# One DMA each way for the relay of the 16x16 base blocks, with a mask on VectorE in place of zeroed tiles

## The chip, the cores and the metric

The kernel runs on the 8 cores of one Trainium2 chip. Every core runs the same program on its own half of one of four sequences; the cores exchange nothing. The time is device microseconds of the slowest core, from one execution of the program. Lower is better.

## The reference, cut to what matters

One layer of a hybrid block: a gated short convolution and a gated delta rule side by side, an output projection, a gated FFN and a final norm. Model width 1024, 8192 tokens per sequence, four heads of 128. The part that the change touches is the triangular solve of the delta rule:

```python
k_beta = k * beta[..., None]
lower = jnp.where(strict, jnp.einsum('bhncd,bhnsd->bhncs', k_beta, k) * decay, 0.0)
tri = lower + jnp.eye(CHUNK, dtype=f32)
rhs = jnp.concatenate([v * beta[..., None], k_beta * jnp.exp(g)[..., None]], axis=-1)
sol = lax.linalg.triangular_solve(tri, rhs, left_side=True, lower=True, unit_diagonal=True)
...
v_new = u_c - jnp.einsum('bhck,bhkv->bhcv', w_c, state)
o_c = jnp.einsum('bhck,bhkv->bhcv', q_c, state) + jnp.einsum('bhcs,bhsv->bhcv', attn_c, v_new)
state = state * jnp.exp(gl_c)[..., None, None] + jnp.einsum('bhck,bhcv->bhkv', k_c, v_new)
```

The kernel works with chunks of 128 tokens, and inverts the 128x128 triangular matrix of each chunk and head.

## The kernel before, in words

**Tiling.** A block is 512 tokens, which is 4 chunks c of 128 tokens with 4 heads each, so 16 matrices ("lanes") of 128x128. Blocks 0 to 7 are the prefix: only the state of the delta rule is carried through them. Blocks 8 to 15 are the core's own, with the full computation and the output. `full(b)` is true for these.

**The inverse.** For each lane the matrix M (`M_dve`, made in `decay`) is cut into eight diagonal 16x16 blocks. These 8 x 16 = 128 base blocks are inverted on VectorE with one block per partition (`lane`, five steps, L1395 to L1445). To get from the layout with a row of M per partition to the layout with a base block per partition, and back, the data makes a trip through DRAM. This trip is the relay:

- `decay` on SyncE (L955) stores M of one chunk to `M_dr`, four stores per block.
- `lane_in` (L964) loads the diagonal blocks from `M_dr` into `lane_M`, as 8 DMAs of 16 partitions, each with 16 x 16 pieces of 32 bytes.
- `lane` computes the inverses and ends with `lane_T` (L1445).
- `lane_out` (L972) stores `lane_T` to `lane_dr`, one DMA of 64 KB.
- `lane_T` (L978) loads the inverses from `lane_dr` onto the diagonal of the tile `T`, again as 8 DMAs of 8 KB.

The rest of `T` must be zero for this. It is cleared once in the setup, and in each chunk by VectorE right after its last use (L1460, in `merge_y` of level 6).

**After the relay.** `base(b, c)` on VectorE waits for `T_in` and transposes T of the chunk into Q (L1451). `merge_y` on TensorE (L716) multiplies M with T, and at level 4 it waits for `T_in` too. VectorE applies a mask to the result (L1457), `merge_t` (L727, L734) makes the 32x32 inverses from it, and levels 5 and 6 go on to 64 and 128. Then come the steps of the state, `st_p` to `st_o`.

**What sets the order.** One list of steps, written out by `order()`, is walked by each engine's program, and every engine takes the steps that concern it. `weave` mixes lists by relative position; `("gap",)` entries only hold a place. `chunk_steps` gives the relay's list: 5 gaps, 5 `lane` steps, `lane_out`, 2 gaps, `lane_T`, then 6 or 4 gaps. The work that is woven with it is the projections of the block (prefix, block 8) or the FFN of the block before (blocks 9 to 15). An engine does its steps strictly in this order, so a wait of SyncE, VectorE or TensorE holds back all that stands behind it.

**SyncE's other DMAs.** All weights of the own blocks come through a ring of four 1 MB slots (`weights`, L892), the inputs through `x_load` (L949), and in the prefix 2 MB pieces of `w_ada` (`ada_load`, L911) and the scaled copies of two weights (`fold`, L931 and L936). They share one queue with the relay.

Of the kernel before, what the change touches and what calls it, by code (L numbers as in the profile page):

```python
# [7 lines left out]
BF = mybir.dt.bfloat16  # L8
# [63 lines left out]
def emit(nblk_own, nblk_pre, known, counts):  # L72
# [27 lines left out]
    dtb_d = din("dtb_bc", [P, 4])  # L100
    cmask_d = din("cmask", [P, 5, P])
    sel_d = din("sel", [48, 16, P])
# [6 lines left out]
    wdn_bf = nc.dram_tensor("wdn_bf", [HID, D], BF, kind="Internal").ap()  # L109
    M_dr = [nc.dram_tensor("m_dr%d" % i, [P, 2048], BF, kind="Internal").ap() for i in range(2)]  # L110
    lane_dr = nc.dram_tensor("lane_dr", [P, 256], BF, kind="Internal").ap()
# [5 lines left out]
    with ExitStack() as es:  # L117
# [17 lines left out]
        onesb = sb("onesb", [P, 2], BF)  # L135
        cmb = sb("cmb", [P, 5, P], BF)
        sel = sb("sel_s", [48, 16, P], BF)
# [90 lines left out]
        def full(b):  # L228
            return b >= nblk_pre
# [39 lines left out]
            ev(n) for n in ("Q0_dve", "y_mm", "t_mm", "q_mm", "W_dve", "T_dve", "T_act", "Q_dve", "Q_act", "Qf_dve"))  # L269
        m_out, m_in, lane_dve, lane_out, T_in, T0_dve = (  # L270
            ev(n) for n in ("m_out", "m_in", "lane_dve", "lane_out", "T_in", "T0_dve"))
        p_mm, R_dve, v_mm, vs_dve, vn_act, ds_mm, S_dve, Sb_act = (
# [81 lines left out]
        def chunk_steps(b, skew):  # L354

            seq = [("base", b)] + [(s, b, lvl) for lvl in range(4, 7) for s in ("merge_y", "merge_t")]
            seq += [("st_p", b), ("st_v", b), ("st_s", b)] + ([("st_o", b)] if full(b) else [])
            out = [("gap",)] * 5 + [("lane", b, i) for i in range(5)] + [("lane_out", b), ("gap",), ("gap",), ("lane_T", b)]
            out += [("gap",)] * (6 if full(b) else 4)
            lanes, out = out, []  # L360
# [176 lines left out]
        def pe_program(pe):  # L537
# [171 lines left out]
            def merge_y(b, c, lvl):  # L709
                t = take("n", ("y", b, c, lvl), W_dve.at(b, c, lvl))  # L710
                add = not full(b) or lvl == 6
                if add:
                    pe.matmul(t[:], lhsT=identb[:], rhs=bch(identb[:]), start=True, stop=False)
                pe.wait_ge(*(T_ev(b, c, lvl - 1) if lvl > 4 else T_in.at(b)))
                for h in range(4):
                    mm = pe.matmul(hs(t, h), lhsT=c4(M[set_of(b)], c)[:, h, :], rhs=c4(T, c)[:, h, :], start=not add, stop=not add or h == 3)  # L716
                mm.then_inc(*y_mm.tick(b, c, lvl))
# [155 lines left out]
        def sync_program(sp):  # L873
# [77 lines left out]
            def decay(b, c):  # L951
                sp.wait_ge(*M_dve.at(b, c))
                if b > 1:
                    sp.wait_ge(*m_in.at(b - 2))
                sp.dma_start(out=M_dr[b % 2][:, c * 512:(c + 1) * 512], in_=M[set_of(b)][:, c, :]).then_inc(*m_out.dma(b, c))  # L955

            def lane_in(b):
# [4 lines left out]
                src = M_dr[b % 2]  # L962
                for k in range(8):
                    sp.dma_start(out=lane_M[16 * k:16 * k + 16, :].rearrange("p (a b) -> p a b", a=16),  # L964
                                 in_=bass.AP(src.tensor, src.offset + k * (16 * 2048 + 16), [[P, 16], [2048, 16], [1, 16]])
                                 ).then_inc(*m_in.dma(b))

# [6 lines left out]
            def lane_T_(b):  # L974
                sp.wait_ge(*lane_out.at(b))
                sp.wait_ge(*(T0_dve.at(b - 1, 3) if b else setup_pool.at("T")))
                for k in range(8):
                    sp.dma_start(out=T[16 * k:16 * k + 16, :, :].rearrange("p a (b c) -> p (a b) c", b=4)[:, :, 16 * k:16 * k + 16],  # L978
                                 in_=bass.AP(lane_dr.tensor, lane_dr.offset + k * 16 * 256, [[16, 16], [256, 16], [1, 16]])
                                 ).then_inc(*T_in.dma(b))  # L980

# [47 lines left out]
        def pool_program(pool):  # L1029
# [6 lines left out]
            def setup():  # L1036
# [5 lines left out]
                pool.memset(Sbf[0], 0.0).then_inc(*setup_pool.tick("S"))  # L1042
                pool.memset(T[:], 0.0).then_inc(*setup_pool.tick("T"))
                pool.memset(lane_Z[:], 0.0).then_inc(*setup_pool.tick("Z0"))
# [131 lines left out]
        def dve_program(dve):  # L1176
# [666 lines left out]
def _cmask():  # L1843
# [79 lines left out]
```

## Time and profile before

| | us |
|---|---|
| median of 3 runs | 2696.18 |
| lowest, highest | 2686.88, 2917.84 |
| the profiled execution | 2679.12 |
| its span (core 4, the slowest) | 2678.1 |
| spans of the 8 cores | 2647.9 to 2678.1 |
| TensorE busy, VectorE busy (core 4) | 2369.2, 1323.3 |

The span goes from the first to the last instruction of the slowest core; about 1 us lies around it. The rows below are of that core. The prefix reaches to about 735 us, block 8 to about 855, and each of blocks 9 to 15 takes some 235 us.

### The profile page before, as it was taken

Reading aid. Unit: us, or ns where it says so; the run is one execution under the profiler, and the core shown is the slowest. Engines: PE = TensorE matmul, PEld = TensorE weight load, DVE = VectorE, ACT = ScalarE, POOL = GpSimd, SP = SyncE. Lnnn points to the kernel's source line nnn. Section 1 sums busy time; section 2 is a strip of 40 time slices with the busy share of each in tenths; the row PEclk is TensorE's granted clock in tenths of the full one; section 3 lists DMA queues with packets and bytes.
Section 4 is the critical chain, followed back from the end, with each engine's and each line's share of the span. In section 5 each row is a group of like instructions: output and inputs, shape, how many; then the busy total and the mean of one; then the engine's idle time right before and its main releaser. Section 6 shows DMA issues by size and latency. Waiting matters only on the chain.

```text
span 2678.1 us, 49167 instructions; the slowest of 8 cores (2647.9 to 2678.1 us)
## 1 busy us (share of the span) xinstructions
PE 2369.2 (88%) x15796; PEld 1290.6 (48%) x16040; DVE 1323.3 (49%) x2785; ACT 982.0 (37%) x1661; POOL 283.8 (11%) x573
## 2 busy tenths in 40 slices
PE   5878887776886999999999989989999999999898
PEld 2435554444554545454454545445544545455443
DVE  1226666666657345534634553463455356345512
ACT  1424455443553532252253225225322522441221
POOL 3100011100002110110111011001101010110100
PEclk8778888887897999999999999999999999999999
DMA  8655467556432335535363553536354443634533
GB/s 198 163 110 155 133 187 178 133 149 175 130 66 84 127 99 171 160 114 165 111 197 104 171 159 109 158 111 204 92 168 141 141 146 123 202 91 140 168 115 131
DMA packets 361171, 380.29 MB, mean 142 GB/s; under 512 B 80944, under 2 KB 314672, under 8 KB 360928
## 3 DMA queue, kind: packets, MB, share of 16 engines
q1 hardware_dynamic: 350688, 355.78, 43.1%
q0 software_dynamic: 10240, 21.35, 5.5%
q8 instruction: 142, 2.33, 0.4%
q14 instruction: 101, 0.83, 0.1%
HBM read 364.35 MB, written 52.95 MB: 156 GB/s over the span
## 4 chain that ended last, share of the span: by engine, by line
PE 67%; DVE 9%; DMA 8%; issue 7%; ACT 3%; SPq 3%; POOL 1%; DVEq 1%; ACTq 0%; POOLq 0%
PE ps L584 29%; PE ps L859 10%; PE ps L590 4%; PE ps L830 4%; PE ps L563 3%; PE ps L625 3%; SPq L978 2%; DMA ring<-wout_bf 2%; DMA ring<-w_ada 1%; PE ps L716 1%; PE ps L573 1%; PE ps L734 1%; DMA arena<-lane_dr 1%; PE ps L636 1%; DVE arena L1523 1%
## 5 line engine op out<-in xcount | busy, mean ns | idle before, releaser
L584 PE MATMUL ps<-arena,ring 128*128 128x512 bf16 x2746 | 626.3, 380 | 5.4 <-DVE arena L1256 1.5
L584 PE MATMUL ps<-h1T,ring 128*128 128x512 bf16 (+1 forms) x1817 | 426.6, 384 | 20.8 <-DVE h1T L1256 10.2
L584 PEld LDWEIGHTS ps<-arena,ring 128*128 128x128 bf16 x2816 | 270.3, 98 | 302.9 <-issue 5.6
L859 PE MATMUL ps<-ring,arena 128*128 128x512 bf16 x1363 | 332.5, 388 | 2.1
L584 PEld LDWEIGHTS ps<-h1T,ring 128*128 128x128 bf16 x1888 | 182.2, 102 | 213.5 <-issue 52.5
L1795 ACT ACTIVATE arena<-ps 128x512 f32<-128x512 f32 x176 | 104.4, 597 | 430.1 <-PE ps L584 430.0
L1573 DVE TENSOR_TENSOR arena<-ps,arena 128x512 bf16<-128x512 f32 x176 | 121.2, 689 | 229.5 <-PE ps L584 214.6
L859 PEld LDWEIGHTS ps<-ring,arena 128*128 128x128 bf16 x1408 | 134.7, 100 | 142.6 <-issue 14.0
L1457 DVE TENSOR_TENSOR arena<-ps,cmb 128x512 bf16<-128x512 f32 x192 | 131.2, 684 | 93.7 <-PE ps L716 92.3
L1033 POOL TENSOR_TENSOR st<-st,prm 128x1 f32<-128x1 f32 (+2 forms) x192 | 163.3, 850 | 29.3 <-POOL st L1141 0.9
L716 PE MATMUL ps<-arena 128*128 128x128 bf16 x768 | 83.9, 238 | 61.9 <-DMA arena<-lane_dr 46.9
L1268 DVE CAST arena<-ps 128x512 bf16<-128x512 f32 (+1 forms) x82 | 55.4, 676 | 157.1 <-PE ps L584 157.1
L1655 ACT ACTIVATE arena<-ps 128x512 bf16<-128x512 f32 (+1 forms) x82 | 48.1, 587 | 227.5 <-PE ps L584 227.5
L563 PE MATMUL ps<-ring,arena 128*128 128x512 f32 x224 | 108.9, 643 | 20.3 <-DMA ring<-w_ada 20.1
L590 PE MATMUL ps<-ring,h1T 128*128 128x512 bf16 x487 | 117.2, 382 | 2.0 <-issue 0.5
L830 PE MATMUL ps<-ring,arena 128*128 128x512 bf16 x496 | 112.5, 382 | 6.5 <-DMA ring<-wout_bf 2.9
L716 PEld LDWEIGHTS ps<-arena 128*128 128x128 bf16 x768 | 64.2, 107 | 107.7 <-issue 82.5
L1088 POOL TENSOR_SCALAR st<-st 128x1 f32<-128x1 f32 x96 | 21.5, 224 | 828.8 <-ACT xsb L1625 828.3
L625 PE MATMUL ps<-arena,diagq 128*128 128x512 bf16 x367 | 102.9, 407 | 4.6 <-issue 2.0
L1746 ACT ACTIVATE arena<-arena 128x512 bf16<-128x512 f32 x64 | 40.3, 629 | 174.8 <-DVE arena L1505 174.7
L1505 DVE SCALAR_TENSOR_TENSOR arena<-arena,scx,ps 128x128 f32<-128x128 f32 x256 | 71.7, 342 | 33.0 <-PE ps L774 30.8
L727 PE MATMUL ps<-arena 128*128 128x128 bf16 x512 | 54.4, 234 | 35.1 <-DVE arena L1457 27.7
(203 smaller groups left out, 3448.1 us busy)
## 6 DMA issues: line engine op xcount, KB each, us to landing
ring<-wgu_bf SPq DMA_DIRECT2D x80, 1024.0 KB, 6.6
ring<-win_bf SPq DMA_DIRECT2D x59, 1024.0 KB, 6.7
ring<-wdn_bf SPq DMA_DIRECT2D x32, 1024.0 KB, 6.3
xin<-x_own SPq DMA_DIRECT2D x48, 512.0 KB, 6.6
ring<-w_ada SPq DMA_DIRECT2D x10, 2048.0 KB, 11.0
xin<-x_pre SPq DMA_DIRECT2D x32, 512.0 KB, 5.8
ring<-wout_bf SPq DMA_DIRECT2D x16, 1024.0 KB, 14.1
out<-arena SPq DMA_DIRECT2D x32, 512.0 KB, 3.2
```

The source lines that it names most:

```text
L563: mm = pe.matmul(t[:], lhsT=crep[:, kc, :], rhs=src[:, kc, :], start=(kc == 0), stop=(kc == 7))
L584: mm = pe.matmul(t[:, 0:n], lhsT=wt[:, kc, j * P:(j + 1) * P], rhs=hT[:, kc, c0:TB], start=(kc == 0), stop=(kc == 7))
L590: mm = pe.matmul(t[:], lhsT=h1T[:, kc, c * P:(c + 1) * P], rhs=wt[:, kc, :], start=(kc == 0), stop=(kc == 7))
L625: mm = pe.matmul(bank[:], lhsT=diagq[:, cc, tap, :], rhs=qkvp[:, cc, 5 + tap:5 + tap + TB], start=(tap == 0), stop=(tap == 3))
L716: mm = pe.matmul(hs(t, h), lhsT=c4(M[set_of(b)], c)[:, h, :], rhs=c4(T, c)[:, h, :], start=not add, stop=not add or h == 3)
L830: mm = pe.matmul(t[:], lhsT=mixT[:, kc, tt * P:(tt + 1) * P], rhs=rtile(("o", b, hf))[:, kc, :], start=(kc == 0), stop=(kc == 7))
L859: mm = pe.matmul(psk(("fd", b, hf, tt))[:], lhsT=actT[:, J, tt * P:(tt + 1) * P], rhs=rtile(("d", b, hf, G))[:, j, :], start=(J == 0), sto ...
L1033: pool.tensor_tensor(out=ap, in0=ap, in1=bass.AP(half.tensor, half.offset, [list(half.ap[0]), [0, n]]), op=ALU.pow).then_inc(*done)
L1457: dve.tensor_tensor(out=c4(W, c), in0=ps3(("y", b, c, lvl)), in1=bch(cmb[:, lvl - 4, :]), op=ALU.mult).then_inc(*W_dve.tick(b, c, lvl))
L1505: op = dve.scalar_tensor_tensor(out=S32[:, h, :], in0=S32[:, h, :], scalar=col4(b, c, EGL_)[:, h:h + 1], in1=hs(psk(("s", b, c)), h), op0= ...
L1573: dve.tensor_tensor(out=actT[:, J, :], in0=psk(("fu", b, J))[:], in1=sl[:, J % 2, :], op=ALU.mult).then_inc(*fa_dve.tick(b, J))
L1795: act.activation(out=sl[:, J % 2, :], in_=psk(("fg", b, J))[:], func=AF.Silu).then_inc(*fs_act.tick(b, J))
```

## The change

The relay's layout in DRAM changes, so that one DMA each way can walk it. `M_dr` becomes 16 lanes of 128 x 128 + 128 elements: with this pitch the diagonal blocks of all lanes lie at one constant step, and one DMA fills all 128 partitions of `lane_M` (2048 pieces of 32 bytes). The stores of M now write 128 x 4 pieces of 256 bytes in place of 128 pieces of 1 KB. On the way back one DMA loads 128 x 16 x 16 elements into a compact tile `base16`. VectorE multiplies it, spread over the 8 block columns, with a new 0/1 mask (`cmb[:, 5, :]`) into T, in `base`, ahead of the transpose. The clearing of T goes. TensorE's `merge_y` of level 4 waits for this multiply (`T16_dve`) in place of the DMA. In the list of steps `lane_T` follows `lane_out` at once; the two gaps move behind it.

```diff
-            out = [("gap",)] * 5 + [("lane", b, i) for i in range(5)] + [("lane_out", b), ("gap",), ("gap",), ("lane_T", b)]
-            out += [("gap",)] * (6 if full(b) else 4)
+            out = [("gap",)] * 5 + [("lane", b, i) for i in range(5)] + [("lane_out", b), ("lane_T", b)]
+            out += [("gap",)] * (8 if full(b) else 6)
...
-                pe.wait_ge(*(T_ev(b, c, lvl - 1) if lvl > 4 else T_in.at(b)))
+                pe.wait_ge(*(T_ev(b, c, lvl - 1) if lvl > 4 else T16_dve.at(b, c)))
...
-                sp.dma_start(out=M_dr[b % 2][:, c * 512:(c + 1) * 512], in_=M[set_of(b)][:, c, :]).then_inc(*m_out.dma(b, c))
+                dst = M_dr[b % 2]
+                sp.dma_start(out=bass.AP(dst.tensor, dst.offset + 4 * c * LP_, [[P, P], [LP_, 4], [1, P]]),
+                             in_=c4(M[set_of(b)], c)).then_inc(*m_out.dma(b, c))
...
-                for k in range(8):
-                    sp.dma_start(out=lane_M[16 * k:16 * k + 16, :].rearrange("p (a b) -> p a b", a=16),
-                                 in_=bass.AP(src.tensor, src.offset + k * (16 * 2048 + 16), [[P, 16], [2048, 16], [1, 16]])
-                                 ).then_inc(*m_in.dma(b))
+                sp.dma_start(out=lane_M[:].rearrange("p (a b) -> p a b", a=16),
+                             in_=bass.AP(src.tensor, src.offset, [[16 * P + 16, P], [P, 16], [1, 16]])).then_inc(*m_in.dma(b))
...
-                sp.wait_ge(*(T0_dve.at(b - 1, 3) if b else setup_pool.at("T")))
-                for k in range(8):
-                    sp.dma_start(out=T[16 * k:16 * k + 16, :, :].rearrange("p a (b c) -> p (a b) c", b=4)[:, :, 16 * k:16 * k + 16],
-                                 in_=bass.AP(lane_dr.tensor, lane_dr.offset + k * 16 * 256, [[16, 16], [256, 16], [1, 16]])
-                                 ).then_inc(*T_in.dma(b))
+                if b:
+                    sp.wait_ge(*T16_dve.at(b - 1, 3))
+                sp.dma_start(out=base16[:], in_=bass.AP(lane_dr.tensor, lane_dr.offset, [[16, P], [2048, 16], [1, 16]])
+                             ).then_inc(*T_in.dma(b))
...
             def base(b, c):
                 dve.wait_ge(*T_in.at(b))
...
+                dve.tensor_tensor(out=T[:, c, :].rearrange("p (a b c) -> p a b c", a=4, b=8),
+                                  in0=bass.AP(blocks.tensor, blocks.offset, [list(blocks.ap[0]), [16, 4], [0, 8], [1, 16]]),
+                                  in1=bass.AP(mask.tensor, mask.offset, [list(mask.ap[0]), [0, 4], [16, 8], [1, 16]]),
+                                  op=ALU.mult).then_inc(*T16_dve.tick(b, c))
                 if b:
                     dve.wait_ge(*v_mm.at(b - 1, c))
+                dve.wait_ge(*T16_dve.at(b, c))
                 dve.transpose(out=Q[:, c, :], in_=T[:, c, :]).then_inc(*Q0_dve.tick(b, c))
...
-                if lvl == 6:
-                    dve.memset(T[:, c, :], 0.0).then_inc(*T0_dve.tick(b, c))
```

The order on TensorE and ScalarE stays as it was. It moves on SyncE and VectorE. First SyncE in block 12, an own block; `ring<-wgu_bf` are 1 MB weight slots, `xin<-x_own` an input tile of 512 KB. Before:

```order
318 L972 DMA lane_dr<-lane_t 128x256 [waits s_lane_dve,s_T_in]
319 L949 DMA xin<-x_own 128x1024 [waits s_x1_dve]
320 L892 DMA ring<-wgu_bf 128x8x512 [waits s_cast_g,s_fg_mm]
321 L892 DMA ring<-wgu_bf 128x8x512 [waits s_cast_g,s_fu_mm]
322 L978 DMA arena<-lane_dr 16x16x16 [waits s_lane_out,s_T0_dve]
323 L978 DMA arena<-lane_dr 16x16x16 x7
324 L949 DMA xin<-x_own 128x1024 [waits s_x1_dve]
```

And now:

```order
292 L974 DMA lane_dr<-lane_t 128x256 [waits s_lane_dve,s_T_in]
293 L951 DMA xin<-x_own 128x1024 [waits s_x1_dve]
294 L980 DMA arena<-lane_dr 128x16x16 [waits s_lane_out,s_T16_dve]
295 L894 DMA ring<-wgu_bf 128x8x512 [waits s_cast_g,s_fg_mm]
296 L894 DMA ring<-wgu_bf 128x8x512 [waits s_cast_g,s_fu_mm]
297 L951 DMA xin<-x_own 128x1024 [waits s_x1_dve]
```

The two weight slots moved behind the relay's load. In blocks 9 to 14 an input tile still stands between store and load; in the prefix, block 8 and block 15 nothing does. In block 0 this is the stretch on SyncE, where `ring<-w_ada` is 2 MB. Before:

```order
29 L972 DMA lane_dr<-lane_t 128x256 [waits s_lane_dve]
30 L911 DMA ring<-w_ada 128x8x512 [waits s_bc_mm]
31 L978 DMA arena<-lane_dr 16x16x16 [waits s_lane_out,s_setup_pool]
32 L978 DMA arena<-lane_dr 16x16x16 x7
33 L949 DMA xin<-x_pre 128x1024 [waits s_xs_act] x3
```

And now:

```order
28 L974 DMA lane_dr<-lane_t 128x256 [waits s_lane_dve]
29 L980 DMA arena<-lane_dr 128x16x16 [waits s_lane_out]
30 L913 DMA ring<-w_ada 128x8x512 [waits s_bc_mm]
31 L951 DMA xin<-x_pre 128x1024 [waits s_xs_act] x3
```

The 2 MB piece moved behind the load. On VectorE the first two bases of block 0 now read as follows; L1301 is the last of the small scalar operations of block 1, L1464 the mask of `merge_y`, L1479 a copy of `merge_t`.

```order
76 L1301 TENSOR_TENSOR sc<-sc,prm 128x16 [waits s_sc_dve,s_gc_mm]
77 L1453 TENSOR_TENSOR arena<-arena,cmb 128x512 [waits s_T_in,s_cmb_in]
78 L1460 STREAM_TRANSPOSE arena<-arena 128x512 [waits s_T16_dve]
79 L1464 TENSOR_TENSOR arena<-ps,cmb 128x512 [waits s_y_mm]
80 L1479 CAST arena<-ps 128x512 [waits s_t_mm]
81 L1464 TENSOR_TENSOR arena<-ps,cmb 128x512 [waits s_y_mm]
82 L1453 TENSOR_TENSOR arena<-arena,cmb 128x512 [waits s_T_in]
```

The L1453 rows are new; before, the transpose stood there alone.

## Rows read from the trace of the kernel before

**Rows 1.** The chain that ended last, shares of the span by engine (page, part 4).

```profile
PE 67%; DVE 9%; DMA 8%; issue 7%; ACT 3%; SPq 3%; POOL 1%; DVEq 1%; ACTq 0%; POOLq 0%
```

**Rows 2.** Waits, whole span: engine, tile, line, releaser; us in total, times, longest.

```profile
DVE arena L1451 <- DMA arena<-lane_dr: 62.0, 11, 13.0
PE ps L716 <- DMA arena<-lane_dr: 46.9, 8, 13.8
```

**Rows 3.** Timeline, TensorE at level 4 of blocks 0, 6, 7, 8: start, us, what, [idle before].

```profile
177.55 0.58 PE L716 MATMUL ps<-arena 128*128 128x128 bf16 x4 [13.78 <-DMA arena<-lane_dr]
...
663.89 0.59 PE L716 MATMUL ps<-arena 128*128 128x128 bf16 x4 [7.69 <-DMA arena<-lane_dr]
...
740.46 0.38 PE L716 MATMUL ps<-arena 128*128 128x128 bf16 x4 [2.15 <-DMA arena<-lane_dr]
...
837.02 0.59 PE L716 MATMUL ps<-arena 128*128 128x128 bf16 x4 [11.65 <-DMA arena<-lane_dr]
```

**Rows 4.** Waits from 900 us to the end (blocks 9 to 15).

```profile
PE ps L716 <- DMA arena<-lane_dr: 8.0, 3, 4.8
```

**Rows 5.** Timeline of SyncE's queue: blocks 0, 6 and 13.

```profile
160.74 0.39 SPq L911 DMA_DIRECT2D ring<-w_ada  x1
162.22 13.22 SPq L978 DMA_DIRECT2D arena<-lane_dr  x8
...
648.33 0.32 SPq L972 DMA_DIRECT2D lane_dr<-lane_t  x1
...
1930.50 0.34 SPq L972 DMA_DIRECT2D lane_dr<-lane_t  x1
...
1931.47 1.00 SPq L892 DMA_DIRECT2D ring<-wgu_bf  x2
1932.62 12.85 SPq L978 DMA_DIRECT2D arena<-lane_dr  x8
```

**Rows 6.** DMA issues: count, KB each, us to landing (median); w_ada: 160.74 alone.

```profile
ring<-w_ada SPq DMA_DIRECT2D x1, 2048.0 KB, 15.3
...
ring<-wgu_bf SPq DMA_DIRECT2D x16, 512.0 KB, 5.0
...
lane_m<-m_dr SPq DMA_DIRECT2D x128, 8.0 KB, 2.1
...
lane_dr<-lane_t SPq DMA_DIRECT2D x16, 64.0 KB, 1.5
```

**Rows 7.** VectorE by shape: busy us, mean ns of one, idle before.

```profile
L1460 DVE MEMSET arena<- 128x512 bf16 x64 | 31.0, 485 | 3.6
L1380 DVE TENSOR_TENSOR arena<-arena 128x512 bf16<-128x512 bf16 x32 | 21.8, 680 | 0.0
```

**Rows 8.** Timeline, block 1, chunk 0: VectorE up to the transpose, TensorE's next merge.

```profile
262.50 0.18 DVE L1301 TENSOR_TENSOR sc<-sc,prm 128x16 f32<-128x16 f32 x1 [0.17 <-DVE sc L1294]
262.67 0.71 DVE L1451 STREAM_TRANSPOSE arena<-arena 128x512 bf16<-128x512 bf16 x1
...
264.21 0.38 PE L727 MATMUL ps<-arena 128*128 128x128 bf16 x4 [3.37 <-DVE arena L1457]
```

**Rows 9.** Timeline, block 8: VectorE's last step ahead of the first base.

```profile
837.05 0.69 DVE L1556 TENSOR_TENSOR arena<-arena,st 128x512 bf16<-128x512 f32 x1 [1.95 <-POOL st L1033]
```

**Rows 10.** Chain in order of time: w_ada's matmuls in block 1; FFN, blocks 12, 13.

```profile
184.69 8.47 PE ps L563 x16
...
1710.54 5.19 PE ps L584 x24
...
1948.96 6.59 PE ps L584 x24
```

**Rows 11.** Timeline, block 12: the load of lane_M, and VectorE's first lane step.

```profile
1678.64 3.76 SPq L964 DMA_DIRECT2D lane_m<-m_dr  x8
...
1686.39 0.16 DVE L1395 CAST lane_z<-lane_m 128x8 f32<-128x8 bf16 x1
```

**Rows 12.** Windows, 175 to 855 us: us, busy PE, PEld, DVE, ACT, POOL, clock, DMA.

```profile
175.00:855.00 680.00, 534.01 (x4362) 337.71 (x4398) 429.17 (x1005) 305.83 (x533) 61.57 (x131) 0.84 0.53 140
```

More of the change, by code:

```diff
@@ L100, in emit @@
     dtb_d = din("dtb_bc", [P, 4])
-    cmask_d = din("cmask", [P, 5, P])
+    cmask_d = din("cmask", [P, 6, P])
     sel_d = din("sel", [48, 16, P])
@@ L109, in emit @@
     wdn_bf = nc.dram_tensor("wdn_bf", [HID, D], BF, kind="Internal").ap()
-    M_dr = [nc.dram_tensor("m_dr%d" % i, [P, 2048], BF, kind="Internal").ap() for i in range(2)]
+    LP_ = P * P + P
+    M_dr = [nc.dram_tensor("m_dr%d" % i, [16, LP_], BF, kind="Internal").ap() for i in range(2)]
     lane_dr = nc.dram_tensor("lane_dr", [P, 256], BF, kind="Internal").ap()
@@ L135, in emit @@
         onesb = sb("onesb", [P, 2], BF)
-        cmb = sb("cmb", [P, 5, P], BF)
+        cmb = sb("cmb", [P, 6, P], BF)
         sel = sb("sel_s", [48, 16, P], BF)
@@ L205, in emit @@
         Sbf = [carve(256, BF) for _ in range(2)]
+        base16 = carve(128, BF, 16)
         osq = Erow
@@ L269, in emit @@
             ev(n) for n in ("Q0_dve", "y_mm", "t_mm", "q_mm", "W_dve", "T_dve", "T_act", "Q_dve", "Q_act", "Qf_dve"))
-        m_out, m_in, lane_dve, lane_out, T_in, T0_dve = (
-            ev(n) for n in ("m_out", "m_in", "lane_dve", "lane_out", "T_in", "T0_dve"))
+        m_out, m_in, lane_dve, lane_out, T_in, T16_dve = (
+            ev(n) for n in ("m_out", "m_in", "lane_dve", "lane_out", "T_in", "T16_dve"))
         p_mm, R_dve, v_mm, vs_dve, vn_act, ds_mm, S_dve, Sb_act = (
@@ L1042, in setup @@
                 pool.memset(Sbf[0], 0.0).then_inc(*setup_pool.tick("S"))
-                pool.memset(T[:], 0.0).then_inc(*setup_pool.tick("T"))
                 pool.memset(lane_Z[:], 0.0).then_inc(*setup_pool.tick("Z0"))
@@ L1448, in base @@
                 dve.wait_ge(*T_in.at(b))
+                if b == 0 and c == 0:
+                    dve.wait_ge(*cmb_in.at())
+                blocks = base16[:, 4 * c:4 * c + 4, :]
+                mask = cmb[:, 5, :]
+                dve.tensor_tensor(out=T[:, c, :].rearrange("p (a b c) -> p a b c", a=4, b=8),
+                                  in0=bass.AP(blocks.tensor, blocks.offset, [list(blocks.ap[0]), [16, 4], [0, 8], [1, 16]]),
+                                  in1=bass.AP(mask.tensor, mask.offset, [list(mask.ap[0]), [0, 4], [16, 8], [1, 16]]),
+                                  op=ALU.mult).then_inc(*T16_dve.tick(b, c))
                 if b:
                     dve.wait_ge(*v_mm.at(b - 1, c))
+                dve.wait_ge(*T16_dve.at(b, c))
                 dve.transpose(out=Q[:, c, :], in_=T[:, c, :]).then_inc(*Q0_dve.tick(b, c))
             def merge_y(b, c, lvl):
-                if b == 0 and lvl == 4:
-                    dve.wait_ge(*cmb_in.at())
                 dve.wait_ge(*y_mm.at(b, c, lvl))
@@ L1850, in _cmask @@
     ms.append(np.where(c >= r, 0.0, NEG).astype(np.float32))
+    ms.append((r // 16 == c // 16).astype(np.float32))
     return np.ascontiguousarray(np.stack(ms, axis=1))
```

## The prediction

> **What bounds the kernel now.** I read the chain that ended last first [rows 1]: two thirds of it is TensorE, but SyncE's queue holds 3% and DMAs 8%, so something that SyncE issues is waited for. The list of waits says what [rows 2]: TensorE stands 46.9 us, in 8 places, and VectorE 62.0 us, in 11, until the relay's load of the inverses has landed. The timeline splits TensorE's share [rows 3]: 13.8 us in block 0, 7.7 in block 6, 2.2 in block 7, 11.7 in block 8. Another 8.0 us stand in three of blocks 9 to 15 [rows 4], of which 4.8 are one wait in block 13. The rest, 46.9 - 13.78 - 7.69 - 2.15 - 11.65 - 8.0 = 3.6, is block 5.
>
> SyncE's queue says why the load is late [rows 5]. In block 13 the inverses are stored at 1930.50. Two weight slots, 2 MB, are issued at 1931.47, and the eight small DMAs behind them take 12.85 us to issue. In block 0 the eight take 13.22 us behind a 2 MB piece of w_ada. The data of the relay is 64 KB; it waits its turn in the queue. So the change attacks a real wait, and the most that it could give on this core is about 47 us plus what the clock loses after the waits. The profiled execution took 2679.12 us (span 2678.1); the sum is made against it. The median of the runs is 2696.18, so 17 us higher, and I put the same difference on it.
>
> **The load's own time.** One DMA of 2048 pieces of 32 bytes does not occur in the trace. From below: one of the eight lands 2.1 us after issue [rows 6]. From above by the same bytes: eight go out in 3.76 us [rows 11] and the last lands 2.1 later, so 5.9. A dearer end comes from the half-width weight slots, 1024 pieces in 5.0 us against 1.5 us for the 128 pieces of the store [rows 6], 3.9 ns a piece; 2048 pieces would land in 9.0. I take 5.0, nearer the row with the same pieces. The inverses are then in SBUF 0.3 + 1.5 + 5.0 = 6.8 us after the store is issued.
>
> **The multiply.** New on VectorE, 64 times, 128x512 with bf16 in and out. The nearest row, also from SBUF, but with one f32 operand, has 0.680 us; a memset of the same shape has 0.485 [rows 7]. I take 0.68. The wait of VectorE for itself adds the 0.17 seen ahead of L1301 [rows 8], so 0.85 on a path. The memset that goes gives 0.485 back, elsewhere. The Trainium skill ("VectorE: DVE Perf Modes", section "Side-by-side: where the cycles go for N=2048 bf16") has two-source operations on packed bf16 at two elements a cycle, an estimate of 0.42 us here; by it the sum below would be 1.3 us lower. No row here shows such an operation.
>
> **Block by block.**
> - Block 0. TensorE is ready at 177.55 - 13.78 = 163.8. The load is issued at 162.2 as before, lands at 167.2, and the merge starts at 168.0, 9.5 us earlier. But the w_ada piece, needed at 184.69 [rows 10], now goes out behind the load, at about 162.7, and took 15.3 us to land [rows 6]: 178.0. So the gain is cut to 184.7 - 178.0 = 6.7 us.
> - Blocks 1 to 4. TensorE does not wait for the load. VectorE comes late to the base, behind small scalar steps (L1301), and TensorE waits 3.37 us for the mask behind the transpose [rows 8]. The multiply goes in ahead of both, so each block loses 0.85: +3.4 us.
> - Block 5. The wait of 3.6 us stays, as VectorE is held at the same steps there: 0.
> - Block 6. TensorE is ready at 663.89 - 7.69 = 656.2; the inverses are in at 648.33 + 6.8 = 655.1, and masked at 656. Weight slots that stood ahead of the load now go out about 2 us later (the store's landing and an issue), and may bring TensorE there 1.7 us later. Gain 7.7 - 1.7 = 6.0 us.
> - Block 7. The wait of 2.15 becomes the multiply: gain 1.4 us.
> - Block 8. The load lands earlier, but VectorE reaches the base only behind L1556, which waits for GpSimd and ends at 837.74 [rows 9]. The 11.7 us are not the load's alone: +0.9 us.
> - Blocks 9 to 15. The inverses are in and masked 7.7 us after the store (1938.2 in block 13), and TensorE is ready at 1948.37 (the first merge after the wait) - 4.8 = 1943.5. VectorE idles there. All 8.0 us go, and with the wait of block 13 the slow stretch behind it: 24 matmuls took 6.59 us there and 5.19 in block 12 [rows 10], 1.4 us. Gain 9.4 us. The input tile left between store and load in blocks 9 to 14 delays the load by some 2 us, which this slack hides.
> - The other 27 bases of blocks 0 to 8. Net VectorE work of 0.68 - 0.485 = 0.2 us each, 5.3 us. From nothing (TensorE has other work) to 27 x 0.85 = 23 us (all on the path). TensorE is idle in 146 of 680 us of that stretch [rows 12]; I take that share, 1.2 us. In the own blocks FFN matmuls cover it.
> - Input side. The load of lane_M and its first use lie 1686.39 - 1678.64 = 7.75 us apart [rows 11]; 5.0 us fit, and the stores in smaller pieces may take up to 2.7 us more. At nothing; if the cover is gone VectorE stops at the lane steps with the evictions behind it.
> - The setup memset of T on GpSimd goes, and SyncE saves 14 issues a block: nothing waits for either.
>
> Sum: -6.7 + 3.4 + 0 - 6.0 - 1.4 + 0.9 - 9.4 + 1.2 = -18.0 us. That makes 2661 against the profiled 2679, and 2696 - 18 = 2678 against the median.
>
> **The rivals.**
> 1. The multiply is on the path everywhere up to block 8. For: the chain of levels 4 to 6 runs base, mask, merge, copy with short covers, and blocks 1 to 4 show it. Against: other chunks' work stands between. Then 23 replaces 1.2: -18 + 22 = +4, so 2700, slower than before. It decides once each of these bases costs more than (18 + 1.2) / 27 = 0.7 us.
> 2. The single DMA is slow, 9.0 us. It lands 4.0 us later than assumed. On the input side 9.0 exceeds 7.75 by 1.3 us, with the smaller pieces of the store about 2; nine blocks without cover lose 18 us. On the output side blocks 6, 7 and 8 lose some 2.5 us each and block 0 another 2. Sum -18 + 18 + 9.5 = +9.5, so 2706, also slower. It decides from about 8 us. The trace speaks against it, as the eight together need 5.9. The Trainium skill ("DMA: Bandwidth & Descriptors", section "Specifications") says that below 512 B a transfer is read, modified and written; here that speaks of the 256-byte stores of M. By it the stores' landing would grow and take part of the cover; no row here has such a store.
> 3. Nothing is gained in blocks 9 to 15, because the load still queues behind the input tile and the older weight slot (the change does not do there what it says): -18 + 9.4 = -8.6, so 2687. Against it: the queue was free when the store was issued, since that landed in 1.5 us [rows 6].
> 4. More is gained. w_ada lands as fast as its fellows and block 0 gives its full 9.5; the multiply costs 0.42; and VectorE, freed of 62 us of waiting [rows 2], evicts earlier. -18 - 2.8 - 1.3 - about 9 (a sixth of the waits beyond TensorE's own and the low clock after them): 2665.
>
> **How the numbers follow.** Forecast 0.52, rival 1 0.13, rival 2 0.07, rival 3 0.13, rival 4 0.15. The likeliest is 2678, with its own range 2668 to 2690. The range of 2656 to 2704 reaches to all rivals but the outer part of the second, and takes in that executions of this kernel differ by some 8 us to either side (2679, 2687 and 2696 were measured). A measurement tells about 2%, 54 us, from no change; no case comes near it on either side. Faster by over 2%: 0.03. Within: 0.94. Slower: 0.03.
>
> **What the changed kernel's profile would show.** TensorE's wait for the load of the inverses gone from blocks 9 to 15 and nearly from 6; in block 0 a new wait of a few us for w_ada; TensorE waiting for VectorE's new multiply in blocks 1 to 5 and 8; the multiply at 0.68 us; the load landing about 5 us after its issue; no wait of VectorE at its first lane step. I am wrong if the single DMAs land far from 5 us, if TensorE's idle time moves to level 4 in the prefix, or if the weight slots issued later are waited for.

## The result and the profile after

| | kernel before | changed kernel |
|---|---|---|
| median of 20 runs each | 2696.89 us | 2679.97 us |
| ratio | 1 | 0.9948, interval 0.9931 to 0.9966 |
| core mean (below) | 2666.3 us | 2656.0 us |

The change is worth 9 to 19 us by the interval, and is no change at 2%. The same kernel was run again with the experiments below, as e4, and gave 0.9942 (0.9919 to 0.9965).

The slowest core's time differs from one execution to the next by 10 us or more. So I also use a **core mean**: the mean span of the four cores of a die, averaged over the dies of all executions. In some executions the four cores of a die show a lower granted clock and take some per cent longer (cores 4 to 7 in the profiled execution of after, mean clock 0.89); the ratio leaves such executions out, the core mean every die with a core at or below 0.93 (0.92 for the fourfold multiply), and the rows below are of cores 0 to 3 of after, or of e4. The standard error of the core mean is 1 to 2 us (the ± below), and the kernel before gave 2666.0, 2667.0 and 2666.2 beside the three sets of experiments. The changed kernel gave 2656.1 and 2655.7; differences from it are taken from 2656.0.

DMA issues of core 0 of e4: count, KB each, median us to landing. They answer to [rows 6].

```profile
m_dr<-arena SPq DMA_DIRECT2D x64, 128.0 KB, 2.0
...
lane_m<-m_dr SPq DMA_DIRECT2D x16, 64.0 KB, 3.5
lane_dr<-lane_t SPq DMA_DIRECT2D x16, 64.0 KB, 1.5
arena<-lane_dr SPq DMA_DIRECT2D x16, 64.0 KB, 4.1
```

One DMA of 2048 pieces lands in 3.5 and 4.1 us. VectorE by shape on core 0 of after, which answers to [rows 7]:

```profile
L1453 DVE TENSOR_TENSOR arena<-arena,cmb 128x512 bf16<-128x512 bf16 x64 | 26.6, 416 | 0.3 <-issue 0.3
```

The multiply takes 0.416 us, and VectorE hardly waits for the load on this core in this execution (0.3 us of idle time before L1453). In the list of waits of core 0 of e4, up to 860 us, TensorE's wait has a new name and is not gone (in [rows 2] it was 46.9 us for the load over the whole span of core 4):

```profile
PE ps L718 <- DVE arena L1453: 37.2, 8, 13.3
PE ps L565 <- DMA ring<-w_ada: 27.8, 3, 20.5
PE ps L586 <- DMA ring<-win_bf: 5.4, 1, 5.4
```

The timeline of TensorE on core 0 of the profiled execution of after shows blocks 0, 6 and 8, beside [rows 3]:

```profile
161.63 0.42 PE L718 MATMUL ps<-arena 128*128 128x128 bf16 x4 [1.27 <-DVE arena L1453]
...
651.68 1.01 PE L586 MATMUL ps<-h1T,ring 128*128 128x128 bf16 x8 [3.98 <-DMA ring<-win_bf]
652.91 0.64 PE L718 MATMUL ps<-arena 128*128 128x128 bf16 x4
...
827.18 0.58 PE L718 MATMUL ps<-arena 128*128 128x128 bf16 x4 [13.16 <-DVE arena L1453]
```

Block 6 starts its merge without a wait, but 1.2 us earlier TensorE stood 3.98 us for a weight slot. In block 8 it waits 13.16 us. It waited 11.1 on this core before; of the 8 cores, 10.4 to 12.6 before and 13.0 to 13.6 in e4.

SyncE's queue, block 9 of core 0, kernel before, answers to [rows 5]:

```profile
981.27 0.34 SPq L972 DMA_DIRECT2D lane_dr<-lane_t  x1
982.24 0.99 SPq L892 DMA_DIRECT2D ring<-wgu_bf  x2
983.38 8.73 SPq L978 DMA_DIRECT2D arena<-lane_dr  x8
```

The same place in e4:

```profile
979.14 0.33 SPq L974 DMA_DIRECT2D lane_dr<-lane_t  x1
980.79 0.37 SPq L980 DMA_DIRECT2D arena<-lane_dr  x1
981.31 3.46 SPq L894 DMA_DIRECT2D ring<-wgu_bf  x2
```

The first weight slot was issued 0.97 us after the relay's store, and is now issued 2.17 us after it, because SyncE stands until the store has landed (1.65 us). That delay is paid for further down.

### The profile page after: what moved, and what is told of

Its sections match the earlier page's. It is cut to its first block, busy times and chain, and to the rows that moved or that the text cites. A ratio compares the mean times of both kernels' runs of the same rounds, so it can differ in the third digit from the quotient of the medians.

```text
span 2798.1 us, 49246 instructions; the slowest of 8 cores (2644.6 to 2798.1 us)
## 1 busy us (share of the span) xinstructions
PE 2509.3 (90%) x16040; PEld 1323.2 (47%) x16040; DVE 1322.5 (47%) x2785; ACT 984.7 (35%) x1661; POOL 282.8 (10%) x572
## 4 chain that ended last, share of the span: by engine, by line
PE 73%; DVE 8%; DMA 8%; issue 6%; ACT 2%; SPq 1%; POOL 1%; DVEq 0%; ACTq 0%; POOLq 0%
PE ps L586 33%; PE ps L861 11%; PE ps L832 4%; PE ps L592 4%; PE ps L565 3%; PE ps L627 3%; PE ps L575 2%; PE ps L638 2%; DMA ring<-w_ada 2%; DMA arena<-w_down 1%; PE ps L718 1%; DMA ring<-wout_bf 1%; PE ps L736 1%; DMA arena<-b_bc 1%; PE ps L799 1%
## 5 line engine op out<-in xcount | busy, mean ns | idle before, releaser
L586 PE MATMUL ps<-arena,ring 128*128 128x512 bf16 x2816 | 697.5, 408 | 6.6 <-DMA ring<-wgu_bf 5.1
L586 PE MATMUL ps<-h1T,ring 128*128 128x512 bf16 (+1 forms) x1888 | 443.7, 388 | 22.2 <-DVE h1T L1256 9.3
L586 PEld LDWEIGHTS ps<-arena,ring 128*128 128x128 bf16 x2816 | 284.6, 103 | 352.6 <-issue 205.7
L861 PE MATMUL ps<-ring,arena 128*128 128x512 bf16 x1408 | 371.1, 417 | 0.0
L861 PEld LDWEIGHTS ps<-ring,arena 128*128 128x128 bf16 x1408 | 142.6, 105 | 164.4 <-issue 103.7
L1464 DVE TENSOR_TENSOR arena<-ps,cmb 128x512 bf16<-128x512 f32 x192 | 131.5, 686 | 112.9 <-PE ps L718 111.4
L718 PE MATMUL ps<-arena 128*128 128x128 bf16 x768 | 84.1, 239 | 51.4 <-DVE arena L1453 38.8
L592 PE MATMUL ps<-ring,h1T 128*128 128x512 bf16 x512 | 129.0, 398 | 0.0
L832 PE MATMUL ps<-ring,arena 128*128 128x512 bf16 x512 | 122.5, 404 | 3.5 <-ACT arena L1790 2.1
L565 PE MATMUL ps<-ring,arena 128*128 128x512 f32 x224 | 102.3, 611 | 25.5 <-DMA ring<-w_ada 25.2
L736 PE MATMUL ps<-arena 128*128 128x128 bf16 x768 | 82.2, 236 | 6.6 <-ACT arena L1665 3.2
## 6 DMA issues: line engine op xcount, KB each, us to landing
ring<-w_ada SPq DMA_DIRECT2D x10, 2048.0 KB, 13.3
```

The source lines that it names most:

```text
L565: mm = pe.matmul(t[:], lhsT=crep[:, kc, :], rhs=src[:, kc, :], start=(kc == 0), stop=(kc == 7))
L586: mm = pe.matmul(t[:, 0:n], lhsT=wt[:, kc, j * P:(j + 1) * P], rhs=hT[:, kc, c0:TB], start=(kc == 0), stop=(kc == 7))
L592: mm = pe.matmul(t[:], lhsT=h1T[:, kc, c * P:(c + 1) * P], rhs=wt[:, kc, :], start=(kc == 0), stop=(kc == 7))
L736: mm = pe.matmul(hs(t, h), lhsT=c4(W, c)[:, h, :], rhs=c4(Q, c)[:, h, :], start=True, stop=True)
L832: mm = pe.matmul(t[:], lhsT=mixT[:, kc, tt * P:(tt + 1) * P], rhs=rtile(("o", b, hf))[:, kc, :], start=(kc == 0), stop=(kc == 7))
L861: mm = pe.matmul(psk(("fd", b, hf, tt))[:], lhsT=actT[:, J, tt * P:(tt + 1) * P], rhs=rtile(("d", b, hf, G))[:, j, :], start=(J == 0), sto ...
```

## The experiments

Each kernel was timed beside the kernel before on the same chip (three sets: e1 to e4, e5 to e8, e9 to e12; the middle one on another chip than the two others). The edits are shortened, and moves in the list of steps are told in words. "Intervals" below are the times from one relay store to the next, mean of the 8 cores of the two profiled executions. I sum them up to block 8 (to the store of block 9) and for the blocks 9 to 15 behind it. Single executions carry chance: e8 has the program of the changed kernel up to the store of block 9 and reached it at 974.2 us, e4 at 980.7. So a sum up to block 8 is good to some 6 us only. Behind it five executions with the same program (e4, e7, e9, e10, e12) agree within 2.1 us.

| kernel | ratio to before | interval | core mean |
|---|---|---|---|
| e1 order alone | 0.9989 | 0.9970 to 1.0009 | 2665.3 ± 0.9 |
| e2 one DMA, old place | 0.9980 | 0.9966 to 0.9994 | 2661.9 ± 1.1 |
| e3 multiply four times | 1.0177 | 1.0152 to 1.0202 | 2716.3 ± 1.4 |
| e4 changed kernel again | 0.9942 | 0.9919 to 0.9965 | 2655.7 ± 1.7 |
| e5 no multiply | 0.9892 | 0.9860 to 0.9924 | 2644.5 ± 2.3 |
| e6 memset kept | 0.9949 | 0.9921 to 0.9978 | 2659.1 ± 1.6 |
| e7 bases earlier | 0.9930 | 0.9905 to 0.9955 | 2654.5 ± 1.6 |
| e8 old order in blocks 9 to 15 | 0.9913 | 0.9881 to 0.9945 | 2654.5 ± 1.7 |
| e9 loads first | 0.9923 | 0.9897 to 0.9949 | 2645.5 ± 1.0 |
| e10 base first | 0.9915 | 0.9890 to 0.9941 | 2646.6 ± 0.9 |
| e11 moves together | 0.9907 | 0.9869 to 0.9945 | 2646.8 ± 1.0 |
| e12 multiply on GpSimd | 0.9926 | 0.9901 to 0.9951 | 2646.9 ± 1.2 |

**Which half of the change gives the gain: e1, e2, e4.**

```diff
e1, against the kernel before:
-            ... [("lane_out", b), ("gap",), ("gap",), ("lane_T", b)]
+            ... [("lane_out", b), ("lane_T", b)]
e2, against the changed kernel:
-            ... [("lane_out", b), ("lane_T", b)]
+            ... [("lane_out", b), ("gap",), ("gap",), ("lane_T", b)]
```

> The kernel before with the new list of steps alone: the eight small loads of the inverses follow the store at once, no multiply, the memset of T kept. Theory A (what counts is what stands ahead of the load in SyncE's queue): TensorE's waits for the load shrink in blocks 0, 6 and 9 to 15 as in the changed kernel, the eight issue in about 4 us instead of 13, and the time is that of the changed kernel or up to 5 us below it, 2675 to 2680 beside 2697 (ratio 0.992 to 0.995). Theory B (what counts is one DMA in place of eight): most of the gain is missing, 2690 to 2697, and the waits stay above 30 us in sum.

> The changed kernel with the two gaps back between store and load, so that w_ada in block 0 and the weight slots in the own blocks go out ahead of the one load again. Theory A: the load lands 12 us or more after its issue where 2 MB stand ahead of it, TensorE's waits are back at 35 us or more in sum, and with the multiply on top the time is 0 to 6 us above the kernel before (ratio 1.000 to 1.002). Theory B: the one load needs one issue in place of eight, lands early all the same, and the time stays at the changed kernel's, ratio about 0.995.

> The changed kernel as it is, on the same chip as the three others, to stand beside them: ratio to the kernel before 0.993 to 0.997.

The order alone gave 0.7 us by the core mean, no gain that can be told from none; one DMA in the old place gave 4; both together 10. Neither theory holds: the two halves need each other. The queue of e1 in block 9 of core 0 says why.

```profile
969.10 0.34 SPq L972 DMA_DIRECT2D lane_dr<-lane_t  x1
970.75 3.75 SPq L978 DMA_DIRECT2D arena<-lane_dr  x8
974.65 1.01 SPq L892 DMA_DIRECT2D ring<-wgu_bf  x2
```

The eight issues are down to 3.75 us, as theory A had it, but the weight slots now leave 5.55 us after the store instead of 0.97. TensorE waits for them (core 0 of e1, from 900 us on):

```profile
PE ps L584 <- DMA ring<-wgu_bf: 11.5, 11, 2.6
```

On the 8 cores the wait for wgu_bf is 9.7 to 14.1 us, mean 12.3; the kernel before has none. By intervals e1 gains 8.4 us up to block 8 and loses 10.6 behind it. Of the 8.4, 3.4 lie ahead of the first store, where its program is that of the kernel before, so they are chance. In the changed kernel (e4) the wait is 0 to 6.6 us, mean 3.2, since one issue stands there in place of eight. In e2 it is gone, though TensorE waits up to 3.7 us in sum for the multiply of chunk 0 there. In e2 the waits of blocks 0 and 6 stay: TensorE stood 12.5 and 7.8 us there on core 0. Behind the weights the one load lands late, 8.6 to 9.7 us after its issue by the medians of the cores, against 3.3 to 4.3 in e4. In e2 the input side too has one DMA in place of eight, which e1 has not; no run has the one without the other.

**What the multiply costs: e3 and e5.**

```diff
e3:
+                for k in range(4):    # each but the last with a semaphore that the next waits for
                     dve.tensor_tensor(out=T[:, c, :]..., in0=blocks, in1=mask, op=ALU.mult)
e5:
-                dve.tensor_tensor(out=T[:, c, :]...
+                if b == 0: dve.tensor_tensor(out=T[:, c, :]...
-    pe.wait_ge(*(T_ev(b, c, lvl - 1) if lvl > 4 else T16_dve.at(b, c)))
+    pe.wait_ge(*(T_ev(b, c, lvl - 1) if lvl > 4 else T_in.at(b) if b else T16_dve.at(b, c)))
```

> The changed kernel with each multiply done four times, each waiting for the one before; 64 x 3 x 0.42 = 80 us more of VectorE, and about 0.1 us for each of the waits between them, so some 1.6 us more for each chunk's base. Theory A (the multiply is on the path only ahead of chunk 0 of blocks 1 to 5, 7 and 8, elsewhere under TensorE's other work, and its loss is partly recovered before the next store): 5 to 12 us above the changed kernel. Rival (it is on the path in all 36 bases of blocks 0 to 8): 36 x 1.6 = 58 us above it. If it is hidden even ahead of chunk 0: under 3 us.

> The changed kernel without the multiply from block 1 on; this leaves out the spreading of the inverses into T, which keeps what the block before left there, and TensorE's merge waits for the load alone. 32 bases in blocks 1 to 8 lose 0.42 + 0.10 us each. Theory A (the fourfold multiply showed that nearly each base of blocks 0 to 8 is on the path, at 0.9 of its time): 15 us below the changed kernel, about 2658 beside 2673. Theory B (the forecast's terms: only chunk 0 of blocks 1 to 5 and 8, the rest at a fifth): 3 to 6 us below. Theory C (the fourfold cost came only from overrunning a slack of about 0.5 us that the single multiply stays inside): 0 to 2 us below.

VectorE on core 0 of e3, chunks 0 and 1 of block 1:

```profile
266.10 2.01 DVE L1456 TENSOR_TENSOR arena<-arena,cmb 128x512 bf16<-128x512 bf16 x4
...
273.43 0.69 DVE L1464 TENSOR_TENSOR arena<-ps,cmb 128x512 bf16<-128x512 f32 x1 [2.30 <-PE ps L718]
274.04 2.00 DVE L1456 TENSOR_TENSOR arena<-arena,cmb 128x512 bf16<-128x512 bf16 x4
276.15 0.71 DVE L1460 STREAM_TRANSPOSE arena<-arena 128x512 bf16<-128x512 bf16 x1
276.79 0.65 DVE L1479 CAST arena<-ps 128x512 bf16<-128x512 f32 x1
```

Each base is 2.01 - 0.42 = 1.59 us longer, and the kernel 60.3 us slower than the changed one by the core mean. By intervals 52.9 us of it lie in blocks 0 to 8, where 36 bases make 57.2: some nine tenths of the added time are on the path (the core mean less the 10.2 us behind block 8 leaves 50). In blocks 9 to 15 it is 10.2 of 44.5. That is the rival's size, which I had given for the extreme. The rows show the mechanism: the bases of chunks 1 to 3 stand between the mask (L1464) of the chunk before and the copy of its product (L1479), for which TensorE's next level waits.

A cost at four times the dose need not be the cost at one, so e5 asks the other way: 2644.5 against 2656.0, 11.5 ± 2.5 us below (13.4 by the ratios). All of it lies before block 9 by intervals (15.5 us against e4 and 9.0 against e8, and nothing behind). 32 bases of 0.52 us (0.42 and 0.10 of waiting for itself) are 16.6, so the single multiply cost about two thirds of its time: between theories A and B, nearer A. But e5 takes away two things, the multiply's length and TensorE's wait until VectorE has come to it (its first merge in blocks 1 to 4 does not wait any more). Only e3 changes the length alone.

**What the memset was worth: e6.**

```diff
                 dve.tensor_tensor(out=c4(W, c), in0=ps3(("y", b, c, lvl)), ...
+                if lvl == 6: dve.memset(T[:, c, :], 0.0)
```

> The changed kernel with the memset of T after the mask of level 6 kept as it was before (it clears what the multiply then overwrites). It shows what its removal was worth: 64 x 0.485 us of VectorE. Theory A (VectorE's time behind a mask is on the path in blocks 0 to 8): 10 to 16 us above the changed kernel, so that memset and multiply cancel. Theory B (the memset lay under TensorE's work): 0 to 4 us above.

3.1 ± 1.9 us above the changed kernel; the ratios overlap. It is at theory B's end: the memset behind the level-6 mask cost about a tenth of its 31 us (with twice the error, nothing to a quarter), though it is longer than the multiply (0.485 us). So the place counts for more than the length.

**Making room for it: e7, e10, e12.**

```diff
e7:  ("base", b, c) moved ahead of ("merge_y", b, c - 1, 5), for b in 0..8, c in 1..3
e10: ("scal0", b + 1) moved behind ("merge_y", b, 0, 4), for b in 0..5
     ("base", 8, 0), ("merge_y", 8, 0, 4) moved behind ("gate_b", 8, 3), ahead of gate_y of chunks 2 and 3
e12: in blocks 0 to 8
+    pool.tensor_tensor(out=T[:, c, :]..., in0=blocks, in1=mask, op=ALU.mult)   # c = 1, 2, 3
```

> The changed kernel with the bases of chunks 1 to 3 of blocks 0 to 8 one step earlier on VectorE: ahead of the level-5 mask of the chunk before, where VectorE waits for TensorE, in place of behind it, where TensorE's copy of the result waits. Theory A (a base's 1.1 us delays the copy of the chunk before by what exceeds TensorE's 0.9 us there): up to 0.5 us for each of 27 bases, 5 to 13 us below the changed kernel. Rival (the mask is as late as the copy was, so it only moves the delay): within 2 us, or slower.

> The changed kernel with the first base of blocks 0 to 5 ahead of the small scalar steps on VectorE, and in block 8 the first base and its merge ahead of the last two y gates. Theory A (TensorE's idle time at chunk 0 there is VectorE's order, not the load and not the multiply's length): the wait for the first multiply falls from 2.5 us to under 1 us in blocks 1 to 5 and from 13 us to about 10 in block 8, in sum 5 to 12 us below. Rival (the scalar steps are then late for the decay behind them): within 2 us.

> The changed kernel with the multiplies of chunks 1 to 3 of blocks 0 to 8 on GpSimd, right behind the landing of the load; VectorE keeps chunk 0 and blocks 9 to 15. Theory A (27 multiplies of 0.52 us on VectorE cost about 10 us in sum, and GpSimd is idle for nine tenths of that stretch): 5 to 10 us below the changed kernel. Rival (GpSimd is slow on this shape or is held by its cast DMAs, so that the transpose of chunk 1 waits for it, or it slows VectorE beside it): 5 us or more above.

e7 gave 1.5 ± 1.9 us: the rival, the delay moves from the copy to the mask. e10 gave 9.4 us by the core mean (well outside the error). In blocks 1 to 4 TensorE's wait for the first multiply fell from 2.4 to 2.9 us (means of 8 cores, e4) to 0.3. TensorE's wait at chunk 0 of block 8 on core 0:

```profile
815.28 0.59 PE L718 MATMUL ps<-arena 128*128 128x128 bf16 x4 [10.17 <-DVE arena L1453]
```

It fell from 13.3 to 10.2, and in block 1 VectorE now goes from one to the other without the scalar steps between (core 0 of e10):

```profile
246.20 0.42 DVE L1453 TENSOR_TENSOR arena<-arena,cmb 128x512 bf16<-128x512 bf16 x1
246.72 0.71 DVE L1460 STREAM_TRANSPOSE arena<-arena 128x512 bf16<-128x512 bf16 x1
247.35 0.65 DVE L1464 TENSOR_TENSOR arena<-ps,cmb 128x512 bf16<-128x512 f32 x1
251.48 0.19 DVE L1294 SCALAR_TENSOR_TENSOR sc<-sc 128x32 f32<-128x32 f32 x1 [3.47 <-ACT sc L1698]
```

e12 gave 9.1 us. GpSimd needs 1.19 us for one, nearly three times as long, but it has the time (busy and mean of one, core 0):

```profile
L1176 POOL TENSOR_TENSOR arena<-arena,cmb 128x512 bf16<-128x512 bf16 x27 | 31.4, 1186 | 9.1 <-DMA arena<-lane_dr 9.1
```

It is no clean second witness for e5, though, because it moved a transfer as well. GpSimd now waits for the load in block 0 and issues its own DMA behind it (core 0):

```profile
160.49 0.37 SPq L981 DMA_DIRECT2D arena<-lane_dr  x1
160.95 1.86 SPq L914 DMA_DIRECT2D ring<-w_ada  x1
...
167.79 0.56 POOL L1078 DMA_DIRECT2D win_bf<-w_in  x1
```

The w_ada piece lands 10.5 us after its issue (mean of 8 cores) in place of 16.0, and the interval of block 0 is 79.2 us, against 85.5 in e4 and 83.3 in e8. From the store of block 1 to that of block 9 e12 took 735.3 us, e4 740.4 and e8 735.3, while e5 took 726.2. So 4 to 6 of the 9 us lie in block 0, where the transfers changed, and what the moved multiplies gave is not shown.

**What the new order pushed back: e8 and e9.**

```diff
e8: +  ("gap",) * (2 if b > 8 else 0) between lane_out and lane_T
e9: ("ada_load", 7) moved ahead of ("lane_out", 0)
    SyncE, at ("proj", 7, 2, 1):
+                    weights(("pj", 7, 0), 3)
```

> The changed kernel with the two gaps back between store and load in blocks 9 to 15 alone, where the slack of 6 us can hide a load behind 2 MB of weights, and the new order up to block 8. Theory A (in the own blocks the weight slots that go out 1.3 us later are waited for, 2 to 4 us in sum): the waits for wgu_bf vanish, and the time is 2 to 4 us below the changed kernel. Rival (the forecast: the own blocks gain 9 us by the new order): 6 to 9 us above it.

> The changed kernel with the piece of w_ada ahead of the store in block 0 (its ring slot is free by then) and one weight slot of block 7 issued three projections earlier, ahead of the store in block 6. Theory A (in block 0 and block 6 the transfers that the new order put behind the load took part of its gain): the wait for w_ada behind block 0's first merges and for win_bf in block 7 shrink by some 5 us each, 3 to 8 us below the changed kernel. Rival (in block 0 the relay queues behind the 2 MB again and the wait only changes its name): block 0 is as in the kernel before, about 5 us worse, block 6 some 3 us better, in sum 0 to 3 us above.

e8: the wait for wgu_bf is gone on all 8 cores, and waits for the multiply of 0 to 6.6 us (mean 1.8) came in its place; core mean 1.5 ± 1.9 us lower. The ratio says more, but from three executions. The rival, that the own blocks gain 9 us by the new order, is refuted; a gain is not shown. e9 gave 10.5 us. SyncE on core 0 of e9, block 6:

```profile
625.23 0.32 SPq L974 DMA_DIRECT2D lane_dr<-lane_t  x1
626.87 0.37 SPq L980 DMA_DIRECT2D arena<-lane_dr  x1
627.39 1.20 SPq L894 DMA_DIRECT2D ring<-win_bf  x1
```

One slot is left behind the load where two stood, and the wait for win_bf, 4.2 to 7.1 us on the 8 cores of the changed kernel, is gone on all 8. In block 0 TensorE waits 6.1 us on average at the first merge (1.2 to 9.5), against 6.7 in e4 (1.3 to 14.8): w_ada ahead of the store does no more harm there than behind it. The wait for w_ada behind the merges, 2.1 us on average in e4, is gone, and the interval of block 0 is 79.3 us.

**All together: e11.** e7, e8, e10 and the weight slot of e9:

> The changed kernel with the moves together: bases of chunks 1 to 3 earlier, first bases ahead of the scalar steps and of the y gates, the weight slot of block 7 earlier, and the old gaps in blocks 9 to 15; w_ada is left where the change put it. If the gains add up: 10 to 20 us below the changed kernel, about 2655 beside 2673. If they overlap: 4 to 8 us below.

2646.8, 9.2 us below the changed kernel and 19.4 below the one before (ratio 0.9907). The changed kernel itself was not run in this third set; the kernel before, at 2666.2, ties it to the first. It is no faster than e9, e10 or e12 alone. Four different edits of some 9 us each do not add up. Why is open; TensorE's clock between 225 and 250 us differs between executions, but it was 1.00 on all 8 cores of e11 and no gain beyond the others came of it.

## Why the prediction was right, and where it was wrong

Forecast -18 us, 2678 by the median; measured -14 (9 to 19) by the ratio, 2679.97 by the median. By the core mean it is -10. The mechanism was right: the load landed early, and the waits for it went. That the median came within 2 us is in part luck: the largest term, the own blocks, was missed, and without its 9.4 us the sum is -8.6, which is rival 3's and close to the core mean.

- **The load's own time: about right.** 5.0 forecast, 3.2 to 4.5 us by the medians of the cores (after and e4), below the value taken and far from the 9.0 of rival 2. Rival 2 spoke of the stores in 256-byte pieces too: they land in 2.0 us, the 1 KB pieces of the kernel before in 1.9 on the same core, and there is no price to be seen here. The Trainium skill ("DMA: Bandwidth & Descriptors", section "Specifications") has transfers below 512 B read, modified and written; at 128 KB a store the trace shows no cost of it beyond that 0.1 us.
- **The multiply's length: too dear.** 0.68 + 0.17 forecast, 0.416 + 0.10 measured. The nearest row had an f32 operand. The Trainium skill ("VectorE: DVE Perf Modes", section "Side-by-side: where the cycles go for N=2048 bf16") has two-source operations on 16-bit data at two elements a cycle, an estimate of 0.42, and the trace agrees with it.
- **The multiply's place: too cheap.** I took a fifth of the net work of 27 bases as on the path, by TensorE's idle share [rows 12]. e5 measures two thirds, e3 some nine tenths of what it adds. The idle share of TensorE tells nothing of an instruction that stands inside a chain in which TensorE and VectorE answer each other. Rival 1 had the mechanism, but its test was not met: it asked for 0.7 us a base, and e5 gives 11.5 over 32, so 0.36. The two errors, too long and too hidden, nearly cancel: the forecast has about +6 us for all multiplies net of the memset (3.4, 0.9, 1.2 and some 0.75 in block 7), and e5 and e6 give 11.5 - 3.1 = 8.4.
- **Blocks 1 to 4, +0.85 each: the mechanism as forecast, smaller.** TensorE waited 3.37 us for the mask [rows 8]. Now it waits twice in the same place (core 0 of e4, block 1):

```profile
251.58 0.38 PE L718 MATMUL ps<-arena 128*128 128x128 bf16 x4 [2.53 <-DVE arena L1453]
253.09 0.56 PE L729 MATMUL ps<-arena 128*128 128x128 bf16 x4 [1.13 <-DVE arena L1464]
```

On the mean of 8 cores and four blocks the two make 3.7 us, so a block loses 0.35 at chunk 0. VectorE's transpose now runs beside TensorE's merge; before, the merge stood ahead of both.

- **The memset: right in sum.** I let it pay 0.485 us against each multiply. Its removal is worth about 3 us (e6), and sits elsewhere.
- **Block 0, -6.7: right in kind.** TensorE's wait fell from 12.9 us (mean of 8 cores) to 6.7 in e4, and w_ada is waited for, 2.1 us on average. But the load landed early on only half of the cores, in 2.9 to 3.1 us on four and in 8.2 to 15.1 on the four others.
- **Block 6, -6.0: the gain there, and half given back.** The wait of 7.3 to 8.3 us went to nothing on all 8 cores, and 4.2 to 7.1 us for win_bf came, where I had allowed 1.7. I had named the slots "waited for" as a sign of being wrong, and they are. e9 takes that wait away again.
- **Block 7, -1.4:** a little more, 1.3 to 2.6 us before on seven cores (6.9 on one), 0.2 to 0.6 in e4. **Block 8, +0.9:** as forecast. The first merge waits 2 us longer, but the wait for the mask behind it is 1.0 shorter (13.4 us for both before, 14.4 in e4, means of 8 cores). **Block 5:** near 0, as forecast (3.6 to 3.9 in e4, 3.1 to 5.5 before).
- **Input side, put at nothing: not quite.** In block 0 the load of lane_M is not covered. From its first issue to its landing it took 5.8 us with eight DMAs (kernel before and e1) and 3.3 with one (e4), and VectorE stood 1.6 and 2.9 us for it on average in the two executions with eight, 1.0 in e4. So 1 or 2 us of the gain may come from there, an estimate; no run has that half alone.
- **Blocks 9 to 15, -9.4: wrong for the kernel, and the largest miss.** The waits for the load are gone, as said. But core 4's 8.0 us [rows 4] were at the upper end of 3.4 to 8.4 on the 8 cores (mean 5.6), and 3.2 us for wgu_bf took their place. By intervals these blocks gained 0.4 us; where the other 2 us went is open. Rival 3 gave this size with another reason, that the load would still queue. The slots that stood ahead of the load had a due time of their own, and the sum had no line for it there.
- **The part of each half was not asked.** The argument was about what stands ahead of the load. By subtraction (an estimate: the multiply +11 of e5, the memset -3 of e6, taken out of the measured 10), the load side of the change is worth some 18 us, where the forecast had 24 (-6.7, -6.0, -2.15 and -9.4); the same subtraction gives some 12 for one DMA in the old place (e2) and 1 for the order alone (e1, which has neither). One DMA in place of eight leaves SyncE free for the weights (the first one goes out 2.17 us after the store, not 5.55), and with it the order pays.

So the gain is real and has the forecast's mechanism up to block 8. It is smaller than the sum, on the core mean, because the load side gave less in blocks 9 to 15 than I had.

## What to carry to other kernels

When a transfer is moved forward in a queue, write a line in the sum for each transfer that it passes, with the time at which that one is needed; eight issues that pass cost TensorE 12 us of waiting here, one cost 3. Price an added instruction by where it stands: inside a chain of answers between two engines it cost two thirds (e5) to nine tenths (e3) of its length here, whatever the engines' busy shares, and the memset behind the chain's last step cost a tenth of its own. When work moves to another engine, look at what that engine's transfers then do. A wait read on the slowest core is a draw out of eight, so read the same row on all cores before it goes into a sum.

## What the runs showed of the hardware

A DMA with nothing ahead of it in its own queue is not thereby quick. SyncE on core 0 of e4, block 0:

```profile
154.11 0.33 SPq L974 DMA_DIRECT2D lane_dr<-lane_t  x1
155.70 0.37 SPq L980 DMA_DIRECT2D arena<-lane_dr  x1
156.16 5.79 SPq L913 DMA_DIRECT2D ring<-w_ada  x1
```

VectorE, same core, waits until the load is in:

```profile
166.02 0.42 DVE L1453 TENSOR_TENSOR arena<-arena,cmb 128x512 bf16<-128x512 bf16 x1 [7.88 <-DMA arena<-lane_dr]
```

The load landed 10.2 us after its issue, 64 KB whose median is 4.1. GpSimd issued a transfer of its own (win_bf) at 156.61, and 2 MB followed at once in the same queue. The 2 MB alone did not hold it. On 76 cores (all executions with this order in block 0: e3 to e8, e10 to e12, and cores 0 to 3 of after) the 2 MB followed within 0.5 us. On 15 of them, all 8 of e12 among these, GpSimd had no transfer under way or issued before the landing, and the load took 2.7 to 4.9 us. On the other 61 it took 2.8 to 15.1 us, over 5 on half of them. No run moves GpSimd's transfer alone.

The granted clock of the same stretch of the same kernel differs between cores. Execution of after, core 0 and then core 2 (busy PE, PEld, DVE, ACT, POOL, clock, DMA share, GB/s):

```profile
225.00:250.00 25.00, 25.00 (x97) 11.18 (x96) 13.76 (x33) 3.40 (x6) 0.00 (x0) 0.81 0.38 116
```

```profile
225.00:250.00 25.00, 21.63 (x130) 10.68 (x130) 16.73 (x46) 4.60 (x10) 0.21 (x1) 1.00 0.52 157
```

On the cores of the 13 other profiled executions most values were 0.81 or between 0.93 and 1.00 as well, and most kernels show both. What decides between them is open. Where it was 0.81, 16 matmuls on w_ada took 8.64 us on core 0 of after, beside 7.10 in the kernel before at 1.00. This stage alone is 1.5 us of chance in any comparison of single executions here.
